# A streaming-encoder layer on eight cores: key/value projection ahead of the query projection, and token factors by row copies

**Profile.** One profiled execution on the slowest core, in us unless ns is written; L12 is line 12 of the kernel. 1 busy time (PEld: TensorE's weight loads), 2 busy tenths in 40 slices (PEclk: granted clock), 3 DMA queues, 4 the chain that ended last, 5 costly groups with the idle time before them and its releaser, 6 DMA issues.

```text
span 244.5 us, 5623 instructions; the slowest of 8 cores (242.3 to 244.5 us)
## 1 busy us (share of the span) xinstructions
PE 229.8 (94%) x2476; PEld 133.2 (54%) x2476; DVE 111.0 (45%) x181; ACT 93.5 (38%) x198; POOL 17.7 (7%) x27
## 2 busy tenths in 40 slices
PE   0699999999999999999999999999999999899973
PEld 0336677776766556555555565565555655453310
DVE  6314979895898212010207865134342525852001
ACT  2404864949994300502047721104040506462000
POOL 0101340002022000000000000000000101010000
PEclk9999999999999999999999999999999999999999
DMA  6999999999999999999999999999999999999921
GB/s 181 228 355 326 324 319 338 351 327 334 340 327 347 323 340 327 324 328 323 336 352 336 336 336 339 316 347 336 343 344 320 306 316 347 334 335 339 331 82 43
DMA packets 11282, 76.66 MB, mean 314 GB/s; under 512 B 1294, under 2 KB 1528, under 8 KB 2426
## 3 DMA queue, kind: packets, MB, share of 16 engines
q1 hardware_dynamic: 10816, 75.37, 92.9%
q10 hardware_dynamic: 442, 0.94, 1.6%
HBM read 76.04 MB, written 0.27 MB: 312 GB/s over the span
## 4 chain that ended last, share of the span: by engine, by line
PE 79%; DMA 11%; DVE 6%; ACT 1%; issue 1%; SPq 0%; ACTq 0%
PE bank L536 38%; PE bank L492 9%; PE bank L494 8%; PE bank L493 8%; DMA stage<-w_down_dram 7%; PE bank L567 4%; PE bank L505 4%; DMA stage<-w_q_dram 4%; PE bank L547 2%; DVE stage_lo L1019 2%; PE bank L763 2%; DVE mem_lo L1043 1%; DVE attention L1036 1%; PE bank L702 1%; ACT w_hi L786 1%; PE bank L574 1%
## 5 line engine op out<-in xcount | busy, mean ns | idle before, releaser
L536 PE MATMUL bank<-stage,h_f 128*32 128x256 f32 (+1 forms) x1536 | 85.6, 380 | 0.0
L536 PEld LDWEIGHTS bank<-stage,h_f 128*32 128x32 f32 (+1 forms) x1536 | 45.4, 101 | 35.7 <-issue 1.8
L1019 DVE TENSOR_TENSOR stage_lo<-stage,w_hi 128x2048 fp32r<-128x2048 f32 x18 | 41.0, 2288 | 15.2 <-ACT w_hi L786 15.1
L786 ACT ACTIVATE w_hi<-stage 128x2048 fp32r<-128x2048 f32 x18 | 33.9, 1909 | 5.6 <-DMA stage<-w_mq_dram 3.1
L1081 DVE TENSOR_TENSOR tok<-bank,root_rows 128x512 f32<-128x512 f32 x16 | 10.3, 686 | 40.5 <-PE bank L536 40.5
L937 ACT ACTIVATE up_t<-bank,params 128x64 f32<-128x64 f32 x44 | 13.7, 414 | 39.2 <-PE bank L567 37.7
L492 PE MATMUL bank<-w_hi,h_hi 128*66 128x512 f32 (+1 forms) x56 | 22.7, 405 | 0.9 <-DVE stage_lo L1019 0.9
L494 PE MATMUL bank<-w_hi,h_lo 128*66 128x512 f32 (+1 forms) x56 | 22.0, 394 | 0.0
L493 PE MATMUL bank<-stage_lo,h_hi 128*66 128x512 f32 (+1 forms) x56 | 22.0, 393 | 0.0
L763 PE MATMUL bank<-stage,act 128*64 128x512 f32 x88 | 19.9, 596 | 1.7 <-DMA stage<-w_down_dram 1.7
L973 POOL TENSOR_TENSOR stat<-stat,neg_half 128x2 f32<-128x2 f32 (+3 forms) x7 | 9.2, 1316 | 130.1 <-DVE stat L1048 130.1
(11 more groups left out here) (130 smaller groups left out, 233.1 us busy)
## 6 DMA issues: line engine op xcount, KB each, us to landing
stage<-w_up_dram SPq DMA_DIRECT2D x22, 1024.0 KB, 14.0
stage<-w_gate_dram SPq DMA_DIRECT2D x12, 1024.0 KB, 14.6
stage<-w_down_dram SPq DMA_DIRECT2D x11, 1024.0 KB, 18.6
stage<-w_conv_dram SPq DMA_DIRECT2D x6, 1024.0 KB, 28.9
stage<-w_branch_dram SPq DMA_DIRECT2D x6, 1024.0 KB, 11.2
stage<-w_o_dram SPq DMA_DIRECT2D x4, 1024.0 KB, 11.8
stage<-w_q_dram SPq DMA_DIRECT2D x4, 512.0 KB, 11.2
stage<-w_mk_dram SPq DMA_DIRECT2D x2, 1024.0 KB, 20.8
```

What stands on the lines that cost most here:

```text
L536: last = nc.tensor.matmul(ps[chunk][quadrant * QUAD:quadrant * QUAD + tokens.stop - tokens.start, half], xs[chunk][:, kk, tokens], w[:, at ...
L786: nc.scalar.activation(w_hi[:, s % SPLIT_SLOTS, 0:WIDTH[PIECES[n]]], staged(n), ACT.Copy).then_inc(hi_ready, 1)
L1019: nc.vector.tensor_tensor(stage_lo[:, n % STAGE_SLOTS, part], staged(n), w_hi[:, s % SPLIT_SLOTS, part].bitcast(f32), ALU.subtract).then_i ...
```

**Old kernel.**

- timed runs, us: 245.53 and 266.52 (median 256.03)
- the profiled execution's own time, us: 246.32
- its span, slowest core, us: 244.5 (cores 242.3 to 244.5)
- granted TensorE clock: 0.997 to 1.0 on all cores
- busy: TensorE, VectorE, ScalarE, GpSimd: 94%, 45%, 38%, 7%
- moved: 76.66 MB, mean 314 GB/s

**Reference program.**

```python
h = rms_norm(x, norm_mix)
b_c, c_c, x_c, q, k, v, mq, g = split(h @ w_in)
y_conv = (b_c * causal_dwconv3(c_c * x_c)) @ w_br_conv
q, k = rms_norm(q by head), rms_norm(k by head)
y_attn = sliding_window_attention(q, k, v, rel_bias, sinks) @ w_br_attn   # window of 2 chunks of 64
mk, mv = split(rms_norm(mem, norm_mem) @ w_mem_kv)                        # 256 memory tokens
y_mem  = memory_attention(rms_norm(mq), rms_norm(mk), mv) @ w_br_mem
g_conv, g_attn, g_mem = split(sigmoid(g + b_gate))
x = x + (g_conv * y_conv + g_attn * y_attn + g_mem * y_mem) @ w_o
gt, val = split(causal_dwconv3(rms_norm(x) @ w_up) + b)
x = x + (silu(gt) * val) @ w_down
```

**Patch.** The tiles of tokens become 68 (own and halo) and 124 (far) instead of 128 and 64. x is loaded as 68 rows, then kv, then the far rows, then q in two pieces of 1 MB, then mem. TensorE turns the near tokens, projects kv for them, turns the far ones, projects kv for them, then q part 0, the memory turns, q part 1, mk, and turns q after mk. The factors of `root_rows` are written by nine short copies (GpSimd for the first set, VectorE for the second) instead of four matmuls and a copy. For side 0 of a pair the turn has 66 rows and 66 columns. mattn moves behind the first piece of gates pair 1, and the split of the last up piece moves ahead. The high split of h and the squares of the inputs are placed elsewhere on ScalarE and VectorE.

```diff
-TILES = ((0, P), (P, TK))
+FAR = TK - TC
+TILES = ((0, TC), (TC, TK))
-Q_PIECES = 4
+Q_PIECES = 2
+ROOT_RUNS = [(0, 0, 0, T), (1, 0, QUAD, QUAD), (1, QUAD, 2 * QUAD, QUAD), (1, 2 * QUAD, 3 * QUAD, T - 2 * QUAD),
+             (2, 0, 2 * QUAD, 2 * QUAD), (2, 2 * QUAD, 0, T - 2 * QUAD),
+             (3, 0, 3 * QUAD, QUAD), (3, QUAD, 0, QUAD), (3, 2 * QUAD, QUAD, T - 2 * QUAD)]
...
-            sp.dma_start(x_t[:, :], x_in[0:P, :]).then_inc(x_loaded, 16)
-            for k in range(Q_PIECES):
-                at_k = k * KD // Q_PIECES
-                load(("q", "piece", k), w_q[at_k // KP][:, at_k % KP * COLS:(at_k % KP + KD // Q_PIECES) * COLS])
-                if k == 0:
-                    sp.dma_start(x_far, x_in[P:TK, :]).then_inc(x_far_loaded, 16)
+            sp.dma_start(x_t[0:TC, :], x_in[0:TC, :]).then_inc(x_loaded, 16)
+            load_all(("kv",), w_kv, 1)
+            sp.dma_start(x_far, x_in[TC:TK, :]).then_inc(x_far_loaded, 16)
+            load_all(("q",), w_q)
             sp.dma_start(mem_t, mem_in).then_inc(mem_loaded, 16)
-            load_all(("kv",), w_kv, 1)
...
+                        tokens = T if side == 0 else P
-                        last = nc.tensor.transpose(ps[:, c * P:(c + 1) * P], tok[:, r, c * P:(c + 1) * P],
-                                                   turned_ident[:, side * QUAD:side * QUAD + P])
+                        last = nc.tensor.transpose(ps[:, c * P:c * P + tokens], tok[0:tokens, r, c * P:(c + 1) * P],
+                                                   turned_ident[0:tokens, side * QUAD:side * QUAD + tokens])
...
+            for k in range(KD):
+                if k % QB == 0:
+                    wait_taken(pe, ("gain", X_INPUTS[k // QB]))
+                project_kv(0, k)
             pe.wait_ge(rel_loaded, 16)
...
+            for n in range(2):
+                turn_input(X_INPUTS[2 + n], x_far[:, n * COLS:(n + 1) * COLS])
+            for k in range(KD):
+                if k % QB == 0:
+                    wait_taken(pe, ("gain", X_INPUTS[2 + k // QB]))
+                last = project_kv(1, k)
+            signal(("kv", "piece", 0), last)
+            project_whole(("q",), own_f, parts=(0,))
             pe.wait_ge(mem_loaded, 16)
             for n in range(4):
-                turn_input(3 + n, mem_t[:, n // 2, n % 2 * COLS:(n % 2 + 1) * COLS])
...
+                turn_input(MEM_INPUTS[n], mem_t[:, n // 2, n % 2 * COLS:(n % 2 + 1) * COLS])
+            project_whole(("q",), own_f, parts=(1,))
...
             for part in range(2):
                 project_memory("mk", part, ps)
+            turn(("q",))
             pe.wait_ge(k_normed, 1)
...
-            turn_roots(0, one_stat("x", 0, T))
...
+            for n, (side, at, to, count) in enumerate(ROOT_RUNS):
+                nc.gpsimd.tensor_copy(root_rows[to:to + count, side:side + 1], one_stat("x", 0)[at:at + count, :]).then_inc(x_spread, 1)
+                pool.wait_ge(x_spread, n + 1)
...
-            pe.wait_ge(scale_ready, 1)
-            turn_roots(1, stats("up_scale", T))
...
-            take_root_rows(1)
+            for side, at, to, count in ROOT_RUNS:
+                ins = nc.vector.tensor_copy(root_rows[to:to + count, side:side + 1], stats("up_scale")[at:at + count, :])
+            then(ins)
```

More of the change, by code:

```diff
@@ L52 @@
 UP_CHUNKS = FB // 2
+X_INPUTS, MEM_INPUTS, FFN_INPUTS = (0, 1, 2, 3), (4, 5, 6, 7), (8, 9)
 QUAD = 32
@@ L125, in _plan @@
         result("gain", n)
-    raw("q", parts=range(Q_PIECES // 2), of=Q_PIECES)
+    BANKED.append(("kv",))
     result("relvec")
-    result("gain", 2)
-    raw("q", parts=range(Q_PIECES // 2, Q_PIECES), of=Q_PIECES)
-    for n in range(3, 7):
+    for n in range(2, 4):
         result("gain", n)
-    BANKED.append(("kv",))
     piece("kv", "piece", 0, finishes=[("kv",)])
-    result("q")
+    raw("q", parts=(0,))
+    for n in range(4, 8):
+        result("gain", n)
+    raw("q", parts=(1,))
     BANKED.extend([("mk", 0), ("mk", 1)])
@@ L137, in _plan @@
     piece("mk", "piece", 1, finishes=[("mk", 0), ("mk", 1)])
+    result("q")
     result("kT")
@@ L149, in _plan @@
     result("mq")
-    result("roots", 0)
     raw("conv", 0, parts=(1,))
@@ L162, in _plan @@
     result("attn")
-    raw_pair("gates", 0, (0,))
+    raw_pair("gates", 0, (0, 1))
     result("conv", 2)
-    raw_pair("gates", 0, (1,))
     result("mprobT", 0)
@@ L168, in _plan @@
     raw_pair("gates", 0, (2, 3))
-    result("mattn")
     for n in (1, 2):
         raw_pair("gates", n, (0,))
+        if n == 1:
+            result("mattn")
         turns("gates", n - 1)
@@ L183, in _plan @@
     raw("wo", 0, parts=(1,))
-    result("gain", 7)
+    result("gain", FFN_INPUTS[0])
     raw("wo", 1, parts=(1,))
     raw_pair("ups", 0, (0,))
[L187 to L190, removed]
+    result("gain", FFN_INPUTS[1])
+    raw_pair("ups", 0, (1, 2, 3))
     for n in range(1, LAST_UP // 2):
@@ L218 @@
 WIDTH = {piece: KD // Q_PIECES * COLS if piece[0] == "q" else PIECE for piece in PIECES}
-ROOT = {name: i + 1 for i, name in enumerate(("x", "q", "mem", "k", "mk", "mq", "x2"))}
+ROOT = {name: i + 1 for i, name in enumerate(("x", "k", "mem", "q", "mk", "mq", "x2"))}
 def trunk(nc, x_in, mem_in, tables_in, rows_in, rel_in, w_q, w_kv, w_mk, w_mq, w_mv, w_conv, w_gate,
@@ L292, in trunk @@
         mprobs = cut(MH, MEM, parts=T, back=2 * COLS)
-        x_far = cut(D, parts=OWN)
+        x_far = cut(D, parts=FAR)
         conv_c = cut(COLS, parts=TC, back=2 * D)
@@ L360, in trunk @@
         GAINED = []
-        for n in range(3):
-            at_b, at_t = (slice(n * QB, (n + 1) * QB), slice(*TILES[0])) if n < 2 else (slice(0, KD), slice(*TILES[1]))
+        for n in range(4):
+            at_b, at_t = slice(n % 2 * QB, (n % 2 + 1) * QB), slice(*TILES[n // 2])
             GAINED.append(("gain_mix", h_f[:, at_b, at_t], None, None, at_b))
@@ L370, in trunk @@
             GAINED.append(("gain_ffn", m_f[:, at_b, :], None, None, at_b))
-        X_INPUTS, MEM_INPUTS, FFN_INPUTS = (0, 1, 2), (3, 4, 5, 6), (7, 8)
         w_loaded = [sem(f"w_loaded{s}") for s in range(STAGE_SLOTS)]
@@ L393, in trunk @@
         y_ready, stored = [sem(f"y_ready{half}") for half in range(2)], sem("stored")
+        rows_cleared, x_spread = sem("rows_cleared"), sem("x_spread")
         dve_chain = sem("dve_chain")
@@ L594, in _, with project_kv @@
             for n in range(2):
-                turn_input(n, x_t[:, n * COLS:(n + 1) * COLS])
-            wait_taken(pe, ("gain", 0))
-            project_whole(("q",), own_f, parts=range(Q_PIECES // 2), of=Q_PIECES)
+                turn_input(n, x_t[0:TC, n * COLS:(n + 1) * COLS])
+            w = whole_piece(("kv", "piece", 0))
+            kv_bank = bank_for(("kv",))
+            def project_kv(t, k):
+                a, b = TILES[t]
+                return nc.tensor.matmul(kv_bank[0:b - a, t * 2 * KV:(t + 1) * 2 * KV], h_f[:, k, a:b],
+                                        w[:, k * 2 * KV:(k + 1) * 2 * KV], start=(k == 0), stop=(k == KD - 1))
+            for k in range(KD):
+                if k % QB == 0:
+                    wait_taken(pe, ("gain", X_INPUTS[k // QB]))
+                project_kv(0, k)
             pe.wait_ge(rel_loaded, 16)
@@ L601, in _ @@
             pe.wait_ge(x_far_loaded, 16)
-            turn_input(2, x_far)
-            wait_taken(pe, ("gain", 1))
-            project_whole(("q",), own_f, parts=range(Q_PIECES // 2, Q_PIECES), of=Q_PIECES)
+            for n in range(2):
[6 more added lines that the diff above has]
+            project_whole(("q",), own_f, parts=(0,))
             pe.wait_ge(mem_loaded, 16)
             for n in range(4):
-                turn_input(3 + n, mem_t[:, n // 2, n % 2 * COLS:(n % 2 + 1) * COLS])
[L608 to L616, removed]
+                turn_input(MEM_INPUTS[n], mem_t[:, n // 2, n % 2 * COLS:(n % 2 + 1) * COLS])
+            project_whole(("q",), own_f, parts=(1,))
             pe.wait_ge(gain_split, 4)
@@ L679, in _ @@
             ps = bank_for(("attn",))
-            pe.wait_ge(padded, 2)
             for kt in range(2):
@@ L688, in _ @@
             own_f = h_f[:, :, 0:T]
-            project_pair("gates", 0, (own_f, own_f), (0,))
+            project_pair("gates", 0, (own_f, own_f), (0, 1))
             turn(("conv", 2))
-            project_pair("gates", 0, (own_f, own_f), (1,))
             pe.wait_ge(mprobs_ready, 1)
@@ L695, in _, with attend_memory @@
             project_pair("gates", 0, (own_f, own_f), (2, 3))
[L696 to L704, removed]
+            def attend_memory():
+                for t in range(2):
+                    wait_taken(pe, ("mprobT", t))
+                    wait_taken(pe, ("mv", t))
+                ps = bank_for(("mattn",))
+                for i in range(MH):
+                    for kt in range(2):
+                        last = nc.tensor.matmul(ps[:, i * T:(i + 1) * T], mv_t[:, kt, i * P:(i + 1) * P],
```

(98 more changed lines are left out.)

**Estimate beforehand.** Weight transfers and TensorE were taken to bind almost equally, the end set by the last landing: 238.60 us, 1.95 us of matmuls, the same copy and store, change 0, less perhaps 0.3 us. Forecast 245.3 us, from 243 to 248.5.

**Outcome.** Run time went up by 3.6%.

The kernel became slower: the ratio of its time to that of the kernel before is 1.0359, with a 95% interval of 1.0317 to 1.0402. Measured side by side, the medians are 246.46 us (10 executions) and 255.92 us (11); in some executions of either kernel, up to 267.06 and 288.0 us, cores ran at a lower granted clock, and the ratio leaves these out. The profiled execution of the kernel after took 255.5 us by its own clock with a span of 253.7 us, against 246.32 and 244.5 us. All eight cores span 250.8 to 253.7 us, so it is not one core's accident.

The account below looks back on a forecast made before the run.

Parts of the forecast that it names:

- The change leaves the bytes as they are. It reorders the first 4.5 MB: Weight and input transfers: same bytes, only the first 4.5 MB reordered, so the end changes by 0.
- Longer rows, perhaps 0.3 us better: First transfers: longer rows may make them run better, taking perhaps 0.3 us off the end.
- Half of kv starts near 10.5 us and takes 3.6 us: TensorE's start: half of kv begins on the first large transfer at about 10.5 us, taking 3.6 us, then q fills in.
- The memory turned near 25 us, mk at 31 to 33 us: TensorE's start: memory tiles turned near 25 us instead of 21.18, mk at 31 to 33 instead of 30.69, up to 2 us lost.
- TensorE may lose 1.7 us without moving the end: Last stage: TensorE idles 1.7 us for data, so it may lose about that much without moving the end.
- the 1 to 2 us I had said: TensorE: narrower turns and the dropped root matmuls give back an estimated 1 to 2 us.
- The DMA engines are always busy, so only bytes move the end: Weight queue: engines full in nearly every slice, never waiting for TensorE, so the end moves earlier only if bytes finish earlier.
- The strongest way to the other side: Later memory chain delays mk by 6 us or more, nothing gives it back, end about 251 us; slower by over 2%: 0.05.
- 5%: Whole kernel: the chance of 0.05 given to a time slower by over 2%.

**Why the prediction was wrong.**

The prediction gave 245.3 us, from 243 to 248.5, with nothing lost; the kernel after took 3.6% longer than before. The main cause of the slower time is the row count of two transfers. The change loads x as 68 and 124 rows instead of 128 and 64, and by the packets in flight (4.1, where 16 can be) the DMA engines took both onto 4 of their 16. The far rows landed at 22.06 us, 20.5 us after their issue, where the 64 rows of before took 9.5 us. TensorE, busy 94% of the kernel before, had no room for that. With 80 and 128 rows loaded and nothing else changed (called the repaired kernel below), cores with a nearly full clock spanned 241.6 to 245.9 us instead of 249.3 to 252.5 us on the same chip, a median 7.8 us less, and the last stage began at 218.8 us instead of 227.2. Before spanned a median 1.3 us less still on that chip, and turning the memory tokens earlier, the one part of the new order that was tried, gave 1.9 us.

**"The change leaves the bytes as they are. It reorders the first 4.5 MB."** This is the step that failed. The prediction took from it that no landing changes but by the order, and put the cost of the transfers at 0. The bytes are the same, but the number of engines that carry them is not, and the landing that mattered, that of the last weight piece, went from 238.60 to 247.39 us. I took the queue for a pipe that delivers in order at one rate, and estimated landings from bytes ahead. The rows of before could not show the difference, as all their row counts divide by 16. Loading the old 128 rows as 124 and 4, with the same bytes in the same order, moved the first work of TensorE from 5.5 to 7.5 us to 13.7 us and later, and lengthened the cores with a full clock by a median 4.8 us on the same chip.

**Longer rows, perhaps 0.3 us better.** Nothing of the sort showed: in the stretch from 15 to 20 us the engines were all busy and moved 184 GB/s, against 335 GB/s before, with 8 KB packets that took 0.69 to 0.74 us instead of 0.31.

**Half of kv starts near 10.5 us and takes 3.6 us.** It started at 10.32 us, as said. Its length was mis-sized: 6.13 us. I had put the 6.49 us of the first q blocks of before down to waits for transfers, but in the repaired kernel, with kv landed before its first matmul, this half still took 5.98 us: most of its 16 matmuls started 0.43 us apart, and the last five 0.21 us apart.

**The memory turned near 25 us, mk at 31 to 33 us.** This is the projection of the memory keys, behind the turned memory tokens. Measured were 31.73 and 40.51 us. In the repaired kernel the memory was turned at 24.73 us on one core and mk started at 32.0 to 34.2 us over all eight, so the estimate was about 1 us low for a kernel whose rows arrive. In the kernel as it is, the late rows pushed it all back.

**TensorE may lose 1.7 us without moving the end.** The 1.7 us for which TensorE waits in the last stage was taken as slack, because the queue was said never to wait for TensorE. The waits of the kernel before say otherwise (what issues the transfers, what it waited for, us in total, times, longest), and so does the work just ahead of the issue of the last weight piece at 220.67 us:

```profile
SPq L428 <- PE bank L536: 93.5, 35, 4.3
...
218.91 1.74 PE bank L763 x8
```

The engines stayed full because ten pieces are on the way, but each issue follows TensorE. After, that last issue came at 229.96 us, 9.3 us later, and its landing took 17.43 us instead of 17.93. So the loss went through to the end almost whole, and only 0.3 us of the 1.7 us was taken up (1.4 us of waiting are left). A loss small enough to be hidden was not tried.

How TensorE came to be late, on the slowest core of each kernel: mk began 9.8 us later. On top came a granted clock of 0.50, the 1.2 GHz level, for the first 13 matmuls of mk, after 3.44 us of waiting; they took 0.43 us each instead of 0.235, about 2.5 us. A wait of 1.3 us for the normalised memory keys near 75 us came last. That makes 13.6 us. The last stage began 9.3 us later on the same two cores, so about 4.3 us were given back in between: 0.9 us is a wait of before at 211 us that is gone, and the rest, which must come from the smaller turns, the dropped root matmuls and the other moves, is more than the 1 to 2 us I had said. How it divides among them was not tried.

**The DMA engines are always busy, so only bytes move the end.** That was so in before. After, the median landing of the gate pieces fell from 14.6 to 6.9 us, and the DMA share to 0.69 from 60 to 80 us: with TensorE late, buffers came free late and the queue had gaps. What these gaps alone cost was not separated.

**The strongest way to the other side** was the late memory chain, delaying mk by "6 us or more", at about 251 us. The delay of mk was of that kind, 9.8 us, but the chain was not its cause: with the memory turned earlier the last stage began 1.7 us sooner, against 8.4 us for the rows. That the prediction named a way to a slower time was right, and that its size came within 5 us was luck. And 5% was too little for slower, as no row had been asked about how a transfer's shape sets its time.

**What to carry to other kernels.**

Before changing a tile's row count, ask what it does to the transfer, not only to the matmul: here 68 and 124 rows instead of 128 and 64 cost some 8 us, and loading 12 and 4 unused rows more took it back. Such a transfer can also delay well-divided ones behind it, as kv was delayed by 10 us when the 124 rows went ahead of it, so a late landing has to be traced to what went ahead of it. "All DMA engines busy" in a profile does not say that the one transfer that is waited for has all of them, nor that they move data at their usual rate; count its packets in flight, and look at the GB/s. And before calling an idle time at the end slack, look what releases the last transfer.

**What the runs showed of the hardware.**

- 124 rows of 4 KB moved at 4.1 packets in flight, 128 rows of x at 10 or more. While the 124 rows moved, 8 KB packets took 0.57 to 0.74 us (median of each 2 us), against 0.31 us in the kernel before, and from 15 to 20 us the core moved 184 GB/s instead of 335. Putting the 124 rows ahead of kv moved kv's first matmul from 10.32 to 20.65 us.
- The first matmuls run slow though the views of the profile show a clock of 1.00. In the repaired kernel, on core 0, kv's matmuls (128x256) took 0.63 us each until 14.2 us and 0.38 us from 14.6 us on, with kv landed throughout. The Trainium skill, page "TensorE: Matmul & The Clock Gate", section "What's actually happening", says that TensorE is at 1.2 GHz by default and activity lifts it to 2.4 GHz. The 0.63 and 0.38 us agree with it. The record of the granted clock does not show it here, as its first entry on this core is at 14.6 us.
- With TensorE idle for 5.13 us up to 22.10 us in the kernel after, the granted clock went to 0.50, the 1.2 GHz level, in the stretch from 20 to 25 us. In the kernel before, with TensorE busy from 10 us on, it never did.
- On two chips some cores fell to a granted clock of 0.81 in the last 40 us, and it cost them 6 to 9 us: cores 2 and 3 of the repaired kernel spanned 249.4 and 250.8 us beside 243.4 and 241.8 us for cores 0 and 1 of the same die. It came in pairs: in every execution of this case the mean clocks of cores 0 and 1, 2 and 3, 4 and 5, and 6 and 7 lay within 0.02 of each other. What chooses the pair was not found.
